# A hybrid decoder layer on eight cores: normed rows transposed by DMA instead of by TensorE

## The diff under test

Item "tp" is gone on all three engines. Behind each "xs" comes an item "xt": SyncE issues one transposing DMA for a 128x1024 bf16 tile, from SBUF to SBUF. An item "hs" then has VectorE scale and shift the eight chunks of 128x512 out of SBUF into `hT`. For w = 1 the transposed rows land in `hT[1]` and are scaled in place; for w = 0 they land in a tile `ts`, which takes the place of `t3` and `sig`, but for the very first block. The load of x, the sums of squares and the "xs" items of the next block's first norm come two ticks earlier. The matmul of the first group that reads `hT` waits for it chunk by chunk. The load of the last projection's weights ("qk") is listed ahead of the "xt" items of w = 1.

```diff
             if n + 1 < self.nb:
-                if t == 43:
+                if t == 41:
                     for tt in range(NT):
                         add(("xl", n + 1, tt))
-                if t in (44, 46, 48, 50):
-                    add(("st", n + 1, 0, (t - 44) // 2))
-                if t == 50:
+                if t in (42, 44, 46, 48):
+                    add(("st", n + 1, 0, (t - 42) // 2))
+                if t == 48:
                     add(("rs", n + 1, 0))
-                if t in (51, 53, 55, 57):
-                    add(("xs", n + 1, 0, (t - 51) // 2))
-                if t in (59, 61):
-                    self.tp(n + 1, 0, (t - 59) // 2, [0, 1, 2, 3])
+                if t in (49, 51, 53, 55):
+                    add(("xs", n + 1, 0, (t - 49) // 2))
+                if t in (50, 52, 54, 56):
+                    add(("xt", n + 1, 0, (t - 50) // 2))
+                if t == 61:
+                    add(("hs", n + 1, 0))
...
             add(("rs", f, 1))
             for tt in range(NT):
                 add(("xs", f, 1, tt))
+            if here:
+                sr = self.wslot(("in", 1024, 512))
+                sv = self.wslot(("in", 512, 512))
+                sq = self.wslot(("in", 0, 512))
+            for tt in range(NT):
+                add(("xt", f, 1, tt))
         elif here:
             self.gz(n)
             add(("bnd", n))
             add(("bnd8", n))
         if here:
-            if n:
-                sr = self.wslot(("in", 1024, 512))
-                sv = self.wslot(("in", 512, 512))
...
             if prev:
-                self.tp(f, 1, 0, None)
-                self.tp(f, 1, 1, None)
-            s = self.wslot(("in", 0, 512)) if n else sq
+                add(("hs", f, 1))
             for i in range(4):
-                self.group("qk", n, i, s)
+                self.group("qk", n, i, sq)
...
-    t3 = sb("t3", (128, NT, 512), BF16)
-    sig = [sb("sig%d" % i, (128, 512), F32) for i in range(2)]
+    ts = sb("ts", (128, 8, TB), BF16)
+    t3 = ts[:, 0:4, :]
+    sig = [ts[:, 4 + 2 * i:6 + 2 * i, :].rearrange("p k t -> p (k t)").bitcast(F32) for i in range(2)]
...
+        def raw(g, w):
+            return ts if w == 0 and g else hT[w]
 
...
+                elif it[0] == "xt":
+                    _, m, w, tt = it
+                    e.wait_ge(xs_done[w], 4 * m + tt + 1)
+                    e.dma_start_transpose(out=raw(m, w)[:, :, tt * 128:(tt + 1) * 128], in_=xs[w][:, tt, :]).then_inc(tr_in[w], 16)
...
-                elif kind == "tp":
-                    _, g, w, half = it
-                    banks = [begin(e, ("tp", g, w, half * 4 + q)) for q in range(4)]
-                    for tt in range(NT):
-                        if half == 0:
-                            e.wait_ge(xs_done[w], 4 * g + tt + 1)
-                        for q in range(4):
-                            kc = half * 4 + q
-                            mm = e.matmul(ps[banks[q]][:, tt * 128:(tt + 1) * 128], lhsT=xs[w][:, tt, kc * 128:(kc + 1) * 128], rhs=ident_b, start=True, stop=True)
-                            if tt == NT - 1:
-                                mm.then_inc(full[banks[q]], 1)
                 elif kind in ("qk", "Q", "K", "f1"):
                     _, g, i, (sl, use) = it
                     w = int(kind == "f1")
-                    if i == 0:
-                        freed(e, ("tp", g, w, 6))
-                        freed(e, ("tp", g, w, 7))
                     k = begin(e, (kind, g, i))
                     weights(e, sl, use)
                     c0 = (i % 4) * 128
                     for kc in range(8):
+                        if i == 0 and kind in ("K", "f1"):
+                            e.wait_ge(hs_s[w], 8 * g + kc + 1)
                         mm = e.matmul(ps[k][:, :], lhsT=wv(sl)[:, kc, c0:c0 + 128], rhs=hT[w][:, kc, :], start=(kc == 0), stop=(kc == 7))
...
-                elif kind == "tp":
-                    _, g, w, half = it
-                    GT, sh0, b = (G1T, 0, g // nblk) if w == 0 else (G2T, 24, g // nblk)
-                    if half == 0:
-                        e.wait_ge(ada_s, 2 * w + 2)
-                    for q in (0, 2):
-                        kc = half * 4 + q
-                        k = ready(e, ("tp", g, w, kc))
-                        e.activation(out=hT[w][:, kc, :], in_=ps[k][:, :], func=AF.Identity, scale=GT[:, kc, b:b + 1],
-                                     bias=adaT[:, sh0 + kc, b:b + 1]).then_inc(free[k], 1)
...
+                elif kind == "hs":
+                    _, g, w = it
                     GT, sh0, b = (G1T, 0, g // nblk) if w == 0 else (G2T, 24, g // nblk)
-                    if half == 0:
-                        e.wait_ge(ada_s, 2 * w + 2)
-                    for q in (1, 3):
-                        kc = half * 4 + q
-                        k = ready(e, ("tp", g, w, kc))
-                        e.tensor_scalar(out=hT[w][:, kc, :], in0=ps[k][:, :], scalar1=GT[:, kc, b:b + 1], scalar2=adaT[:, sh0 + kc, b:b + 1],
-                                        op0=ALU.mult, op1=ALU.add).then_inc(free[k], 1)
+                    e.wait_ge(ada_s, 2 * w + 2)
+                    if w == 0 and g:
+                        e.wait_ge(pv_s, plan.steps_before[g - 1] * 2 + plan.block_steps(g - 1) * 2)
+                    e.wait_ge(tr_in[w], 64 * (g + 1))
+                    for kc in range(8):
+                        e.tensor_scalar(out=hT[w][:, kc, :], in0=raw(g, w)[:, kc, :], scalar1=GT[:, kc, b:b + 1], scalar2=adaT[:, sh0 + kc, b:b + 1],
+                                        op0=ALU.mult, op1=ALU.add).then_inc(hs_s[w], 1)
```

More of the change, by code:

```diff
@@ L117, in __init__ @@
                     self.items.append(("xs", 0, 0, tt))
+                    self.items.append(("xt", 0, 0, tt))
             if j:
@@ L124, in __init__ @@
         self.items.append(("aw", 4))
-        for half in range(2):
-            self.tp(0, 0, half, [0, 1, 2, 3])
+        self.items.append(("hs", 0, 0))
         for n in range(self.nb + 1):
@@ L182, in ada @@
         self.items.append(("at", j))
-    def tp(self, g, w, half, banks):
-        for q in range(4):
[L186 to L191, removed]
     def front(self, n):
@@ L294, in front @@
         else:
-            for half in range(2):
-                self.tp(f, 1, half, None)
+            add(("hs", f, 1))
             if n > 1:
@@ L370, in gla, with block_steps @@
         self.items.append(("gla", g, k, c))
+    def block_steps(self, g):
+        return 16 * (g % self.nblk + 1)
     def moba(self, T, g):
@@ L619, in build_nc @@
         xs_done = [sem("xs_made%d" % i) for i in range(2)]
+        tr_in = [sem("xs_transposed%d" % i) for i in range(2)]
+        hs_s = [sem("h_scaled%d" % i) for i in range(2)]
         x1_done = sem("attn_residual_added")
```

## What the kernel has to compute

```python
def rmsnorm(x, g):
    xf = x.astype(jnp.float32)
    y = xf * lax.rsqrt(jnp.mean(xf * xf, axis=-1, keepdims=True) + EPS)
    return y.astype(x.dtype) * g

def modulate(h, shift, scale):
    return h * (1.0 + scale[:, None, :]) + shift[:, None, :]

# reference(), x is (32, 2048, 1024)
ada = silu(c) @ w_ada + b_ada
shift_a, scale_a, gate_a, shift_m, scale_m, gate_m = split(ada, 6)
h = modulate(rmsnorm(x, g_mix), shift_a, scale_a)
gq, gk, gv, gr, gg, mq, mk, mv = split(h @ w_in)
o_gla = gla_mixer(gq, gk, gv, log_a(gg))           # chunked gated linear attention
o_gla = rmsnorm(o_gla, g_gla_out) * silu(gr)
o_moba = moba_mixer(mq, mk, mv, rel_bias)          # block-sparse softmax attention
x = x + gate_a[:, None, :] * (concat([o_gla, o_moba]) @ w_out)
h = modulate(rmsnorm(x, g_mlp), shift_m, scale_m)
x = x + gate_m[:, None, :] * (square(relu(h @ w_ff1)) @ w_ff2)
return rmsnorm(x, g_final)
```

## Baseline

| what | value |
|---|---|
| device time, median of 3 | 3955.67 us (3954.9 to 3973.72) |
| span of the profiled execution, slowest core | 3951.0 us |
| spans of all cores in it | 3920.9 to 3951.0 us |
| mean granted TensorE clock, by core | 0.965 to 0.970 |
| busy: TensorE matmul, VectorE, ScalarE | 92%, 51%, 48% |
| chain that ended last, by engine | TensorE 73%, VectorE 10%, DMA 6%, issue 6%, ScalarE 4% |
| SyncE's DMA queue | 529.63 MB, 42.6% of 16 DMA engines' span |
| moved in all | 562.99 MB, mean 142 GB/s |

### Profiler output for the unedited kernel

The page is one execution under the profiler, slowest core; times in us unless marked ns, Lnnn a source line. Parts: engine busy times, 40 slices in busy tenths (PEclk is TensorE's granted clock), DMA queues, the critical chain, the costliest instruction groups (busy, mean ns, idle before and its releaser), DMA issues.

```text
span 3951.0 us, 65030 instructions; the slowest of 8 cores (3920.9 to 3951.0 us)
## 1 busy us (share of the span) xinstructions
PE 3622.0 (92%) x18893; PEld 1575.7 (40%) x19254; DVE 2029.2 (51%) x4197; ACT 1908.8 (48%) x3858; POOL 32.4 (1%) x51
## 2 busy tenths in 40 slices
PE   5848799999999999999999999999999999999988
PEld 2324344433444443343344444343344444443333
DVE  2245365464565655374465646465375646446442
ACT  2334436545453645546453545646544454645531
POOL 1000000000000000000000000000000000000000
PEclk7859899999999999999999999999999999999989
DMA  9988953443435353452445444352354545352244
GB/s 226 190 179 143 180 169 97 135 149 106 147 126 192 118 182 108 128 160 77 140 148 165 146 141 159 118 160 86 107 171 150 162 138 171 94 180 91 86 142 135
DMA packets 476271, 562.99 MB, mean 142 GB/s; under 512 B 12719, under 2 KB 445183, under 8 KB 475940
## 3 DMA queue, kind: packets, MB, share of 16 engines
q1 hardware_dynamic: 446612, 529.63, 42.6%
q0 software_dynamic: 29328, 29.18, 5.7%
HBM read 544.96 MB, written 61.87 MB: 154 GB/s over the span
## 4 chain that ended last, share of the span: by engine, by line
PE 73%; DVE 10%; DMA 6%; issue 6%; ACT 4%; DVEq 0%; ACTq 0%; SPq 0%; POOL 0%; POOLq 0%
PE ps L885 28%; PE ps L921 21%; PE ps L1046 7%; PE ps L1025 4%; PE ps L892 3%; PE ps L1034 2%; DVE s_rp L1414 2%; DMA s_wslot<-wb 2%; DMA s_x<-w_ada 2%; PE ps L911 1%; PE ps L872 1%; DVE s_x L1420 1%; DMA wb_in<-w_in 1%; ACT s_Pt L1237 1%; DVE s_t L1433 1%
## 5 line engine op out<-in xcount | busy, mean ns | idle before, releaser
L885 PE MATMUL ps<-s_hT,s_wslot 128*128 128x512 bf16 x5473 | 1298.7, 385 | 64.1 <-DMA s_wslot<-wb 32.9
L1237 ACT ACTIVATE s_Pt<-ps,s_nbias 128x512 bf16<-128x512 f32 (+3 forms) x1280 | 728.7, 621 | 652.4 <-PE ps L1034 359.7
L921 PE MATMUL ps<-s_wslot,s_arena 128*128 128x512 bf16 x4017 | 923.0, 379 | 4.2
L885 PEld LDWEIGHTS ps<-s_hT,s_wslot 128*128 128x128 bf16 x5632 | 542.1, 99 | 690.9 <-issue 109.9
L921 PEld LDWEIGHTS ps<-s_wslot,s_arena 128*128 128x128 bf16 x4096 | 397.8, 98 | 458.7 <-issue 0.2
L1531 DVE TENSOR_TENSOR s_arena<-s_arena 128x512 bf16<-128x512 bf16 x512 | 217.8, 425 | 660.1 <-ACT s_arena L1252 652.7
L1252 ACT ACTIVATE s_arena<-ps 128x512 bf16<-128x512 f32 x448 | 266.5, 595 | 423.6 <-PE ps L885 423.1
L892 PE MATMUL ps<-s_wslot,s_hT 128*128 128x512 bf16 x1507 | 342.0, 382 | 27.0 <-DMA s_wslot<-wb_in 15.2
L1046 PE MATMUL ps<-s_Pt,s_Vint 128*128 128x512 bf16 (+3 forms) x1217 | 335.8, 353 | 28.6 <-issue 10.5
L1504 DVE TENSOR_TENSOR s_Pt<-s_Pt,s_Mown 128x256 bf16<-128x256 bf16 (+1 forms) x512 | 126.8, 255 | 291.6 <-ACT s_Pt L1237 277.9
L1025 PE MATMUL ps<-s_Qt,s_Kt 64*128 64x512 bf16 (+3 forms) x1280 | 245.0, 356 | 24.2 <-ACT s_Pt L1237 20.2
(11 more groups left out here) (175 smaller groups left out, 3021.1 us busy)
## 6 DMA issues: line engine op xcount, KB each, us to landing
s_wslot<-wb SPq DMA_DIRECT2D x256, 1024.0 KB, 5.3
s_wslot<-wb_in SPq DMA_DIRECT2D x93, 1024.0 KB, 6.7
s_R<-x SPq DMA_DIRECT2D x128, 512.0 KB, 8.8
s_wslot<-wb_out SPq DMA_DIRECT2D x32, 1024.0 KB, 8.2
out<-s_x SPq DMA_DIRECT2D x60, 512.0 KB, 4.8
wb<-w_ff POOLq DMA_DIRECT2D x16, 1024.0 KB, 37.1
s_arena<-w_ada SPq DMA_DIRECT2D x4, 2048.0 KB, 24.1
s_x<-w_ada SPq DMA_DIRECT2D x8, 1024.0 KB, 17.2
```

The lines of the kernel that those rows point to most:

```text
L885: mm = e.matmul(ps[k][:, :], lhsT=wv(sl)[:, kc, c0:c0 + 128], rhs=hT[w][:, kc, :], start=(kc == 0), stop=(kc == 7))
L921: mm = e.matmul(ps[k][:, :], lhsT=uT[:, fc, tt * 128:(tt + 1) * 128], rhs=wv(sl)[:, fl, :], start=(fc == 0), stop=(fc == 31), skip_group_c ...
L1237: e.activation(out=Pt[:, (2 * st + par) % NPT, lo:TB], in_=ps[k][:, lo:TB], func=AF.Exp, bias=nbias[:, h:h + 1], scale=1.0).then_inc(free[ ...
```

## Expected

TensorE, busy 92% of the span, was taken as the bound. Of about 130 us (68 us transposes plus idle time), half the idle was counted, giving near 100 us, less 20 us for queued weight loads: 3875 us, range 3815 to 4040.

## Measured

The kernel now needs 2.5% more time.

The changed kernel is slower: 4071.06 us median of 4 runs (4038.44 to 4415.21), beside 3959.73 us for the kernel before. The ratio is 1.0246, 95% interval 1.0204 to 1.0289. In some runs, of any kernel, one die or both show a lower granted clock; they stay in the medians and are left out of the ratios, here the one of 4415.21 us, while the other three took 4038.44, 4046.14 and 4095.99 us.

A forecast was written before the change was run, and what follows sets the result against it.

The forecast's parts named there:

- For the first norm they start some ten steps ahead and have slack.: At the first norm, the added transposing transfers on the weights' queue were said to start early enough; no size in us given.
- The term of 20 us for weight loads behind transposes: On the queue that also brings the weights: 20 us taken off the gain for weight loads queuing behind the transposing transfers.
- The gain of 100 us: At 32 places, two norms in each of 16 blocks: removed TensorE transposes and half the idle time before them, near 100 us.
- The load on VectorE does not grow.: At each norm, VectorE swaps four evictions of 805 ns for eight scalings of at most 375 ns each.
- Four transposes fit into the 12 us before the MLP.: At the second norm, four transfers and the scaling have about 12 us, enough even at up to twice a plain load's 5.3 us.
- The strongest way to the other side, 4050 us: Transposing transfers at quarter rate, 21 us per megabyte: second-norm waits of 12 us or more, late first-norm weights; slower given 0.3.

## Afterwards

### Why the prediction was wrong

The forecast was 3875 us, 2.1% faster; the kernel came out slower, at a ratio of 1.0246. The main cause is the order of DMA issues on SyncE's queue. In ticks 50 to 56 the change lists each of the first norm's transposes between loads of ff2 weights, and SyncE waits for VectorE's normed rows before each (518.7 us of waiting on core 4, 50 times). The load behind it goes out only then, although its slot is already free, and TensorE's ff2 matmuls wait for weights 61.3 us instead of 1.2. With the four transposes listed behind the last ff2 load instead (the late listing below), and nothing else changed, that wait was 0.6 us and the kernel took 3937.04 us, a ratio of 0.9959 (0.9944 to 0.9975).

Three kinds of stretches are used below, all cut at starts of matmuls in the traces of core 4: an ff2 stretch is a block's first to last ff2 matmul, a front runs from there to the first score of the next attention, and an ff1 stretch from there to the next ff2 matmul. By them, the 60.5 us that core 4 lost are 84 us for late ff2 weights, less 28 us gained at the first norm, less 1.4 us at the second (59 us gained in the fronts, 57.5 us lost in the ff1 stretches), and some 5 us outside these stretches.

**"For the first norm they start some ten steps ahead and have slack."** This step failed. The transposes had slack; the loads listed behind them had not. The weights of ticks 52, 56 and 60 are listed two to four ticks behind the last transpose ahead of them, and a load takes 5.8 us. I looked at when the transposed rows are needed and not at what a blocked issue holds back.

**The term of 20 us for weight loads behind transposes.** Mis-sized, and what it stood for was not what cost the time: not transposes ahead of a load in the queue, but SyncE waiting ahead of it. The ff2 stretches took 1215.5 us on core 4 with the change and 1131.3 us with the late listing, so the term is 84 us. Of this, 61 us are idle time of TensorE. The rest, some 23 us, is matmuls at a lower clock. The ff2 matmuls by line, core 4, of the kernel before, the changed one and the late listing (count | busy us, mean ns | idle before, releaser; 76 records of the changed kernel are missing):

```profile
L921 PE MATMUL ps<-s_wslot,s_arena 128*128 128x512 bf16 x4096 | 933.0, 379 | 1.2 <-DMA s_wslot<-wb 1.2
```

```profile
L915 PE MATMUL ps<-s_wslot,s_arena 128*128 128x512 bf16 x4020 | 941.4, 385 | 65.3 <-DMA s_wslot<-wb 61.3 <-issue 0.2
```

```profile
L916 PE MATMUL ps<-s_wslot,s_arena 128*128 128x512 bf16 x4096 | 928.4, 379 | 0.6 <-DMA s_wslot<-wb 0.6
```

A matmul took 6 ns longer on average, 25 us over the 4096 of them, and the granted clock of the 16 ff2 stretches was short of full speed by 23.9 us in sum, against 0.0 us with the late listing.

**The gain of 100 us: all of the transposes, 68 us, and half of the idle time before them.** Only the first norm's share was there to keep: the ff2 stretches fell from 1159.0 to 1131.3 us once the loads were in time, 28 us against 14 times 2.14 us of removed transposes (30 us). At the second norm I counted as much again and more. The fronts did give back 59 us, the 4 us a place that had been counted, but the ff1 stretches behind them took 57.5 us, for which the forecast had no term. With that half of the change alone the kernel took 3965.97 us, ratio 1.0013 (0.9978 to 1.0048). The transposes stood on the path as it was drawn, but next to a second one of almost the same length, through VectorE. VectorE's work between the norm multiply and the first gated queries takes about as long with or without TensorE's transposes. Its records on core 4, timeline, of the kernel before and then of the changed one (in each the norm multiply, the evictions or scalings, and the first of the gated queries):

```profile
1748.32 2.74 DVE L1317 TENSOR_SCALAR s_arena<-s_x,s_rstd 128x1024 bf16<-128x1024 f32 x4 [2.03 <-ACT s_rstd L1112]
...
1758.68 2.96 DVE L1326 TENSOR_SCALAR s_hT<-ps,s_G2T,s_adaT 128x512 bf16<-128x512 f32 x4
1761.57 0.67 DVE L1463 SCALAR_TENSOR_TENSOR s_qAz<-ps,s_arena 64x512 bf16<-64x512 f32 x1
```

```profile
1769.72 2.74 DVE L1301 TENSOR_SCALAR s_arena<-s_x,s_rstd 128x1024 bf16<-128x1024 f32 x4 [2.03 <-ACT s_rstd L1106]
...
1780.08 2.67 DVE L1310 TENSOR_SCALAR s_hT<-s_hT,s_G2T,s_adaT 128x512 bf16<-128x512 bf16 x8
1782.67 0.68 DVE L1447 SCALAR_TENSOR_TENSOR s_qAz<-ps,s_arena 64x512 bf16<-64x512 f32 x1
```

13.25 us before (1761.57 less 1748.32) and 12.95 us after. TensorE, rid of its transposes, arrives early. The first attention scores of most blocks are written to PSUM banks that VectorE empties in making the gated queries, and TensorE waits for them, in all 56.2 us on core 4 instead of 1.6, of which 38.4 us lie in the fronts; then it runs its next matmuls at a lower clock:

```profile
1785.41 0.37 PE L1019 MATMUL ps<-s_Qt,s_Kt 64*128 64x512 bf16 x1 [2.88 <-DVE s_qBz L1448]
1788.03 0.58 PE L1019 MATMUL ps<-s_Qt,s_Kt 64*128 64x512 bf16 x1 [2.25 <-DVE s_qBz L1448]
```

In the ff1 stretches three things grew: the rest of that wait, 17.8 us; in three of the 14 places, the wait of the first ff1 matmuls for a bank that VectorE empties in making the gated keys, from 4.6 to 19.3 us in sum; and the time short of full clock, from 5.1 to 47.9 us, which in part falls on the waits. How the 57.5 us divide among them is not shown.

Two experiments bear out that VectorE's list bounds this place, and not TensorE's work. With 32 dummy matmuls put back in each of 15 fronts, the fronts and ff1 stretches together did not grow (2203.4 to 2199.0 us on core 4). With VectorE's eight scalings moved behind the gated queries, on top of the late listing, the kernel took 3919.36 us instead of 3937.04; the move cut the wait for the queries from about 56 us to 28.8 and made one of 32.7 us for the scaled rows.

**The load on VectorE does not grow.** Right: eight scalings took 2.67 us where four evictions had taken 2.96, 0.33 us each against a bound of 375 ns.

**Four transposes fit into the 12 us before the MLP.** Right: VectorE waited for transposed rows 8.0 us in the whole kernel, once at its start and once in the last block, and at none of the places between. The Trainium skill, "Advanced Engine Details and Errata", section "X-Bar Transpose (TRN2)", says that transposing DMAs are as fast as regular ones. The trace comes near to it: four transposes of the second norm, 1 MB in all, had landed 7.1 us after the first was issued (median of the 16 places of core 4), where a plain 1 MB load lands in 5.8 us.

**The strongest way to the other side, 4050 us, was slow transfers.** Its time was near the measured one by luck, and its mechanism was not what happened: the transfers were quick at both norms, with 2.8 and 3.5 us to landing for 256 KB. Weights did come late at the first norm, as it said, but behind a waiting SyncE and not behind slow bytes.

### What to carry to other kernels

A queue that issues DMAs in order is itself a resource: before a DMA that waits for computed data is put on it, look at what stands behind it and how soon that is wanted, and list it behind the loads whose buffers are already free. Work taken off the busiest engine is worth its time only where that engine is the last to arrive; at a place where another engine follows it within a few microseconds, compare both paths first, or put the work back as a dummy and see whether anything moves. Stretches cut at fixed instructions, compared kernel by kernel, showed here that one half of the change carried nearly all the loss and that the other had a gain and a loss that cancelled.

### What the runs showed of the hardware

Short waits of TensorE cost more than their length here: the late ff2 weights made it wait 61 us and cost the ff2 stretches 84 us. Another place where the clock fell behind a wait: core 4 of the kernel before and of the changed one, 10 us from the first score of the same block's attention on (windows: TensorE, its weight loads, VectorE, ScalarE, GpSimd busy, then the granted clock, DMA share and GB/s):

```profile
1766.30:1776.30 10.00, 8.77 (x51) 3.29 (x50) 4.25 (x8) 5.76 (x10) 0.00 (x0) 1.00 0.34 105
```

```profile
1782.00:1785.40 3.40, 0.53 (x3) 0.06 (x2) 3.35 (x8) 0.00 (x0) 0.00 (x0) 1.00 0.76 213
1785.40:1795.40 10.00, 7.15 (x24) 1.94 (x25) 5.02 (x9) 3.29 (x6) 0.00 (x0) 0.66 0.29 90
```

Behind 3.40 us in which TensorE was busy for 0.53, the clock over the next 10 us was 0.66 on average, a mix of its two levels of 1.2 and 2.4 GHz, where it had been 1.00 in the kernel before. Over the whole kernel the clock of core 4 fell from 0.968 to 0.954. It is no measure of the time by itself: with the late listing it was 0.958, and the kernel was faster than before.

The issue of a transposing DMA held SyncE for 1.23 to 1.26 us in the median, and that of the plain load behind it in the same stretch for 0.53 us. The transposing issue is the dearer one, though these microseconds are small beside the 518.7 us of waiting ahead of them.
